# Later output projections in layer 1, an earlier load and another step order in the last job, and thirty matmuls ahead of the first input

## What was changed

Seven edits. In layer 1 every output projection `wo` of a mixer is issued one unit later and the weights of some steps differ. `lp` of the last job is taken from the end of the list of side steps to its start, and writes to a part of the buffer of blocks instead of `pT` (it waits for the last down projection of the job before). In the last stretch the steps `res` (normalised row on ScalarE, then two GpSimd operations for scale and bias) are placed differently among the held gate steps and the transposes, and the steps `tr`, `gt` and `gb` of the last job take turns on eight PSUM banks instead of four. At the start VectorE sets a tile to ones and TensorE runs 30 matmuls on it, whose results are overwritten.

```diff
@@ post_steps
-    if j + 1 < NJ:
+    if j + 2 < NJ:
         out.append((("lp", j + 1), 0))
@@ pre1_steps
-    out += [(("q1", j, cc), 0.9) for cc in range(8)]
-    out += [(("k1", j, m), 0.9) for m in range(2)]
-    out += [(("v1", j, t), 0.7) for t in range(NT)]
+    out += [(("q1", j, cc), 0.8) for cc in range(8)]
+    out += [(("k1", j, m), 0.8) for m in range(2)]
+    out += [(("v1", j, t), 0.5) for t in range(NT)]
...
-        if u > 2:
-            t, half = (u - 3) // 2, (u - 3) % 2
-            out.append((("wo", j, t, half), 0.2))
+        if u > 3:
+            t, half = (u - 4) // 2, (u - 4) % 2
+            out.append((("wo", j, t, half), 0))
...
-            out.append((("sc", j, u, 0), 1.0 if u > 2 else 1.8))
+            out.append((("sc", j, u, 0), 1.0 if u > 3 else 1.8))
...
-    out += [(("wo", j, NT - 1, 0), 1.5), (("nrm", j, 1, NT - 2), 0), (("res", j, 1, 0), 0), (("wo", j, NT - 1, 1), 0.7)]
+    out += [(("wo", j, NT - 2, 1), 1.0), (("rst", j, 1, NT - 2), 0)]
+    out += [(("wo", j, NT - 1, 0), 1.0), (("nrm", j, 1, NT - 2), 0), (("res", j, 1, 0), 0), (("wo", j, NT - 1, 1), 0.7)]
@@ whole_order
-            side = side[1:]
+            side[0] = (("lp", j), 0)
             side, held = side[:-8], side[-8:]
...
-    return out + last[:at] + rows[:2] + held[:4] + rows[2:] + held[4:] + last[at:]
+    out.insert(out.index(("nrm", NJ - 1, 2, 0)) + 1, rows[0])
+    last[at + 4:at + 4] = rows[2:]
+    return out + last[:at] + [rows[1]] + held + last[at:]
@@ build_nc
+        def p_in(j):
+
+            return pT[:].rearrange("p k t -> p (k t)") if j < NJ - 1 else blk(0, 0, 2)
...
+            elif k in ("tr", "gt", "gb") and step[1] == NJ - 1 and (k != "tr" or step[2] == 2):
+                side[step] = turn % 8
+                turn += 1
...
+                pe.wait_ge(S["dve_warm"], 1)
+                for i in range(WARM):
+                    pe.matmul(ps[i % 2][:], lhsT=xnb[:, 0, 0:128], rhs=xnb[:, 0, 128:640], start=True, stop=True)
...
+                dve.memset(xnb[:, 0, 0:640], 1.0).then_inc(S["dve_warm"], 1)
...
-                        if j:
+                        if j == NJ - 1:
+                            if due("pe_dn", N("dn", j - 1, 1, 3, NT - 1)):
+                                pool.wait_ge(S["pe_dn"], N("dn", j - 1, 1, 3, NT - 1))
+                        elif j:
...
-                        pool.dma_start(out=pT[:].rearrange("p k t -> p (k t)"), in_=pt_d[layer, group_of(j)]).then_inc(S["pT"], 16)
+                        pool.dma_start(out=p_in(j), in_=pt_d[layer, group_of(j)]).then_inc(S["pT"], 16)
```

More of the change, by code:

```diff
@@ L387, in ring_plan @@
     return place, behind, first
+WARM = 30
 class Reached:
@@ L403 @@
 PE_SEMS = ["up", "dn", "tr", "gt", "pj", "hp", "gkl", "da", "v", "q", "k", "ra", "ab", "kh", "c1", "c2", "ot", "wo", "q1", "k1", "v1", "sc", "va"]
-DVE_SEMS = ["ini", "cv", "up", "dn", "bst", "mv", "nmr", "nrm", "tr", "gt", "pj", "gb", "hc", "hp", "gkl", "db", "v", "q", "k", "rb", "ab", "sf", "og", "ot",
+DVE_SEMS = ["warm", "ini", "cv", "up", "dn", "bst", "mv", "nmr", "nrm", "tr", "gt", "pj", "gb", "hc", "hp", "gkl", "db", "v", "q", "k", "rb", "ab", "sf", "og", "ot",
             "wo", "q1", "v1", "sc", "vd", "vc", "car"]
@@ L729, in _ @@
                         for k2 in range(2):
-                            ins = pe.matmul(ps[b][:], lhsT=pT[:, k2, tile_of(t)], rhs=wpj[:, half_of(half * 2 + k2)], start=(k2 == 0), stop=(k2 == 1))
+                            ins = pe.matmul(ps[b][:], lhsT=p_in(j)[:, k2 * 512 + t * 128:k2 * 512 + t * 128 + 128], rhs=wpj[:, half_of(half * 2 + k2)], start=(k2 == 0), stop=(k2 == 1))
                         ins.then_inc(S["pe_pj"], 1)
```

## The computation

```python
for i in range(2):
    # i = 0: gated linear attention in chunks of 64; i = 1: sliding-window attention
    mix = gla_mixer(h, ...) if i == 0 else swa_mixer(h, ...)
    h = layer_norm(alpha * h + mix, ln1_g[i], ln1_b[i])
    h = layer_norm(alpha * h + sqrelu_mlp(h, w_up[i], w_down[i]), ln2_g[i], ln2_b[i])
    gate = sigmoid(h @ ple_w_gate[i] + ple_b_gate[i])
    h = h + gate * (p[i] @ ple_w_proj[i])

# swa_mixer, per block of 128 queries, 16 query heads on 4 key/value heads of size 64
qkv = x @ w_qkv + b_qkv
scores = (q @ k_band.T) * hd ** -0.5          # banded, 256 keys per block
pr = exp(scores - m)                          # m holds the sink logit too
out = (pr / denom) @ v_band
return out @ w_out + b_out

# sqrelu_mlp
h = relu(x @ w_up); return (h * h) @ w_down
```

## The kernel as it stood

| what | value |
|---|---|
| time, median of 3 runs | 3216.89 us (3216.33 to 3218.57) |
| profiled execution, its own time | 3232.7 us |
| span of its slowest core (3 of 0 to 7) | 3231.1 us |
| spans of the 8 cores | 3206.9 to 3231.1 us |
| mean granted TensorE clock of core 3 | 0.985 (0.992 or 0.993 on cores 0, 1, 4 to 7) |
| TensorE (PE) busy | 3098.8 us, 96% |
| VectorE (DVE), ScalarE (ACT), GpSimd (POOL) busy | 1501.6, 1556.2, 851.7 us |
| HBM traffic over the span | 210 GB/s |

### One profiled run, no edit

The page is one execution under the profiler, slowest core; times in us unless marked ns, Lnnn a source line. Parts: engine busy times, 40 slices in busy tenths (PEclk is TensorE's granted clock), DMA queues, the critical chain, the costliest instruction groups (busy, mean ns, idle before and its releaser), DMA issues.

```text
span 3231.1 us, 47749 instructions; the slowest of 8 cores (3206.9 to 3231.1 us)
## 1 busy us (share of the span) xinstructions
PE 3098.8 (96%) x15968; PEld 1434.3 (44%) x15968; DVE 1501.6 (46%) x2395; ACT 1556.2 (48%) x2803; POOL 851.7 (26%) x519
## 2 busy tenths in 40 slices
PE   6889999999999999999999999999999999999997
PEld 2444444444444444444444444344444434444443
DVE  3640445445354553545545354553535455453515
ACT  4663345546455464554545445454544535454442
POOL 1330213124131241412305124050412405051222
PEclk9988999999999999999999999999999999999998
DMA  9859876869878798785744836264463626446342
GB/s 289 194 130 188 238 221 153 222 170 239 221 175 219 173 235 228 175 220 167 225 154 144 241 131 220 104 221 152 157 218 137 227 104 221 149 154 215 128 157 82
DMA packets 91342, 597.62 MB, mean 185 GB/s; under 512 B 10496, under 2 KB 11008, under 8 KB 31232
## 3 DMA queue, kind: packets, MB, share of 16 engines
q1 hardware_dynamic: 77184, 498.41, 46.8%
q0 software_dynamic: 13920, 96.15, 17.1%
HBM read 583.18 MB, written 93.85 MB: 210 GB/s over the span
## 4 chain that ended last, share of the span: by engine, by line
PE 81%; DVE 6%; ACT 5%; issue 4%; DMA 2%; POOL 1%; DVEq 0%; ACTq 0%; SPq 0%; POOLq 0%
PE ps L669 25%; PE ps L686 22%; PE ps L895 6%; PE ps L716 6%; PE ps L908 3%; PE ps L781 3%; PE ps L791 3%; PE ps L801 3%; PE ps L701 2%; PE ps L730 1%; DMA lnr_sb<-bor 1%; PE ps L928 1%; PE ps L950 1%; PE ps L918 1%; PE ps L968 1%
## 5 line engine op out<-in xcount | busy, mean ns | idle before, releaser
L669 PE MATMUL ps<-xT,ring 128*128 128x512 bf16 x4096 | 961.1, 384 | 0.7 <-ACT xT L1308 0.4
L686 PE MATMUL ps<-ring,ar 128*128 128x512 bf16 x4096 | 953.3, 382 | 0.1
L669 PEld LDWEIGHTS ps<-xT,ring 128*128 128x128 bf16 x4096 | 399.2, 99 | 469.9 <-issue 56.8
L686 PEld LDWEIGHTS ps<-ring,ar 128*128 128x128 bf16 x4096 | 388.1, 98 | 472.0 <-issue 67.7
L1552 POOL TENSOR_TENSOR h<-h,lnr_sb 128x1024 f32<-128x1024 f32 x128 | 318.1, 2485 | 658.1 <-ACT h L1321 618.3
L1272 ACT ACTIVATE tmpa<-ps 128x512 f32<-128x512 f32 x512 | 302.3, 591 | 375.0 <-PE ps L669 374.7
L1555 POOL TENSOR_TENSOR h<-h,lnr_sb 128x1024 f32<-128x1024 f32 x128 | 315.2, 2463 | 18.9 <-POOL h L1552 0.9
L895 PE MATMUL ps<-ring,xT 128*128 128x512 bf16 x1024 | 240.0, 382 | 42.8 <-DVE xT L1244 36.6
L1003 DVE TENSOR_TENSOR ar<-tmpa,ps 128x512 bf16<-128x512 f32 x128 | 87.9, 686 | 403.5 <-ACT tmpa L1272 403.5
L1276 ACT ACTIVATE ar<-tmpa 128x512 bf16<-128x512 f32 x384 | 241.8, 630 | 37.2 <-ACT tmpa L1272 2.6
L716 PE MATMUL ps<-ring,xT 128*128 128x512 bf16 x1024 | 245.4, 384 | 3.2 <-DVE xT L1043 3.0
(11 more groups left out here) (137 smaller groups left out, 3404.2 us busy)
## 6 DMA issues: line engine op xcount, KB each, us to landing
ring<-wsb SPq DMA_DIRECT2D x354, 1024.0 KB, 7.5
lnr_sb<-lnr POOLq DMA_DIRECT2D x32, 1024.0 KB, 8.6
wsb<-ring SPq DMA_DIRECT2D x26, 1024.0 KB, 14.1
wsb<-ws POOLq DMA_DIRECT2D x23, 1024.0 KB, 15.2
ring<-ws POOLq DMA_DIRECT2D x20, 1024.0 KB, 13.2
h<-x SPq DMA_DIRECT2D x32, 512.0 KB, 16.5
hmid<-h SPq DMA_DIRECT2D x32, 512.0 KB, 8.3
h<-hmid SPq DMA_DIRECT2D x32, 512.0 KB, 12.0
```

What stands on the lines that cost most here:

```text
L669: ins = pe.matmul(ps[b][:], lhsT=wt[:, ((m % 4) * 8 + kc) * 128:((m % 4) * 8 + kc + 1) * 128], rhs=xT[c][:, kc, :], start=(kc == 0), stop= ...
L686: ins = pe.matmul(ps[b][:], lhsT=blk(c, kk)[:, tile_of(t)], rhs=wt[:, half_of(kc)], start=(kk == 0), stop=(kk == 31))
```

## On the chip

Faster: a run takes 1.4% less time than it did.

| | before | after |
|---|---|---|
| lowest and highest of the undisturbed executions | 3216.33 to 3219.05 us | 3171.98 to 3173.37 us |
| ratio | | 0.986 (95% interval 0.9836 to 0.9884) |
| span of core 7 in the profiled execution | 3206.9 us | 3163.1 us |
| first score of layer 1 on core 7, at | 1616.9 us | 1617.6 us |
| from there to the start of the last down projection's last matmul | 1537.3 us | 1501.4 us |

The median of all four executions of the changed kernel is 3438.1 us, because two of them were disturbed (the whole of one die at a clock of 0.83); the ratio leaves these out. The kernel became 45 us faster, by 1.4%. The table takes core 7 in both, since the core that the earlier trace rows show had an extra stretch of lower clock early in the profiled execution before. Its three stretches add up to the whole: +0.7 - 35.9 - 8.6 = -43.8 us. So four fifths of the gain lie in layer 1.

A forecast was written before the change was run, and what follows sets the result against it. The prediction took TensorE, busy for 96% of the span, to bound the kernel. Layer 1, the end and the start were taken off: 3217 - 33 - 12 - 1 = 3171 us, range 3158 to 3189 us.

The forecast's parts named there:

- Layer 1, forecast 33 us: Layer 1: output projection one unit later removes nearly all of 30 waits for the scaled output, 36.6 us; 33 us counted.
- The weights: Layer 1, strongest way to end slower: packed ScalarE and VectorE make eight mixers wait 8 us each, 3235 us; slower 0.03.
- The end, forecast 12 us: Last job: load moved to the front, clock regained, last transposes sooner; 12 us counted.
- the first two terms: Last job: the 7.24 us wait for the gate input's load goes, and some 2 us of clock returns.
- the 3 us for the order and the banks: Last job: rows off ScalarE ahead of held gates, and eight banks for four, start the last transposes about 3 us sooner.
- The clock's 2 us: Last job: the load's pause leaves 16 and 8 matmuls at half clock; some 2 us should return.
- The start, forecast 1 us: Start: 30 early matmuls warm TensorE for the 32 that lose about 2.4 us; 1 us counted, as idle time intervenes.

The follow-up runs named there:

- the layer-1 order alone: The kernel before with only the output projection of layer 1 one unit later and the new step weights: 3178.78 us, ratio 0.9878.

## Review

### Why the prediction came out as it did

The main cause is shown: in layer 1 TensorE stood about 30 times, 36.6 us in all, before an output projection for the scaled attention output, and the projection issued one unit later does not stand there. With the layer-1 order alone the kernel took 0.9878 of its time, 39 us less; the whole change took 45 us.

**Layer 1, forecast 33 us.** The forecast was that one unit more, some 9 us, removes nearly all of these waits of 1 to 2.3 us, with a little left at the last unit of a mixer. The mechanism held: no wait for the scaled output is left, and the distance alone, with the old weights, gave a ratio of 0.9893. The size was a little low: from the first score to the last down projection the changed kernel took 35.9 us less on one and the same core, and 36.0 us less by the medians of the eight cores. On that core TensorE's idle time fell by 32.8 us, from 46.8 to 14.0. The 36.6 us went, and with them 5.1 us at the transposes; in their place came six waits of 1 us each, which the forecast did not have: one unit later the output projection sometimes waits for VectorE to read the attention's denominators out of the PSUM bank that it writes. Two things fit the other 3.1 us, though no run takes them apart. A projection that waited 1.03 us by the list started 1.43 us after the start of the scores before it, and one that did not wait 0.33 us after: a stop costs 1.10 us, 0.07 more than listed, or 2 us for thirty. And behind one wait of 2.27 us the next 16 matmuls took 2.55 and 2.96 us for eight each, where eight at full clock take 1.89, which is 1.7 us.

**The weights.** The forecast had them as the danger of a slower kernel, by waits of 8 us per mixer elsewhere. With them alone the kernel was slower, by 0.26%, but at the old place: the quicker pace brings the projection nearer to its input, 49.7 us of waits instead of 36.6. Other waits shrank, so that the idle time in layer 1 grew by 5.8 us only, on one core; 11.4 us more came from slower matmuls behind the longest waits. Behind the later projection the new weights help instead, by 7 us of the layer's stretch (medians 1509.0 and 1502.3 us), as the waits of the transposes shrink from 5.9 to 0.8 us.

**The end, forecast 12 us, the step that failed in size.** The forecast put 7.24 us on the load, 2 us on clock and 3 us on transposes that would start sooner. By the medians of the eight cores the stretch behind the last down projection became 7.4 us shorter (8.6 on core 7). The early load alone shortened it by 9.1 us, which is the first two terms, and all edits of the last job by 8.8; the 3 us for the order and the banks are missing. (The whole change shows less than the 8.8 because the last gate's first 16 matmuls ran slowly on five of its eight cores, and on three where the last job's edits stood alone.) The clock's 2 us came from the eight matmuls behind the load's wait, 3.62 us before and 1.89 with the early load alone. The 16 that took 5.22 us, which the forecast named with them, stand ahead of that wait and behind another, of 2.96 us; with the early load alone they took 4.5 to 6.5 us. The last gate's first matmul came 20.0 us behind the last down projection's last matmul, against 18.9 before, on core 7. VectorE shows the reason: in that stretch its busy time grew from 15.7 to 18.2 us, and its idle time fell from 3.1 to 1.7. The wait of 2.34 us that it had for ScalarE's sigmoid before is gone, as the forecast had it, and two costs took its place. First, the cut takes the last eight steps of the list, and since `lp` left that list, these are eight gate steps instead of seven: VectorE does five gate additions behind the last down projection instead of four. Second, in the new order GpSimd's first work on a normalised row starts before VectorE has come to its last normalised tile. VectorE on core 7 before (start us, length us), and below it GpSimd:

```profile
3157.55 0.80 DVE L1032 TENSOR_SCALAR xnb<-h,mv,rstd 128x1024 bf16<-128x1024 f32 x1
...
3158.87 0.68 DVE L1065 SCALAR_TENSOR_TENSOR fbuf<-fbuf,ps 128x512 f32<-128x512 f32 x1
3159.65 0.69 DVE L1070 SCALAR_TENSOR_TENSOR h<-fbuf,h 128x512 f32<-128x512 f32 x1
...
3163.28 0.69 DVE L1065 SCALAR_TENSOR_TENSOR fbuf<-fbuf,ps 128x512 f32<-128x512 f32 x1 [2.34 <-ACT fbuf L1327]
3164.07 1.53 DVE L1070 SCALAR_TENSOR_TENSOR h<-fbuf,h 128x512 f32<-128x512 f32 x1
```

```profile
3160.19 2.37 POOL L1552 TENSOR_TENSOR h<-h,lnr_sb 128x1024 f32<-128x1024 f32 x1 [31.38 <-ACT h L1321]
```

and after:

```profile
3123.36 2.03 DVE L1049 TENSOR_SCALAR xnb<-h,mv,rstd 128x1024 bf16<-128x1024 f32 x1
3125.32 0.67 DVE L1082 SCALAR_TENSOR_TENSOR fbuf<-fbuf,ps 128x512 f32<-128x512 f32 x1
3126.09 2.05 DVE L1087 SCALAR_TENSOR_TENSOR h<-fbuf,h 128x512 f32<-128x512 f32 x1
```

```profile
3122.51 2.33 POOL L1572 TENSOR_TENSOR h<-h,lnr_sb 128x1024 f32<-128x1024 f32 x1 [28.48 <-ACT h L1338]
3124.98 2.61 POOL L1575 TENSOR_TENSOR h<-h,lnr_sb 128x1024 f32<-128x1024 f32 x1
```

With GpSimd at work the tile takes 2.03 us instead of 0.80 and the sum of two SBUF operands 2.05 instead of 0.69, while the operation that has one operand in PSUM stays at 0.67. Both slow operations end 0.55 us after the GpSimd operation that was at work when they began. The Trainium skill, in "SBUF — State Buffer", section "SBUF: two separate sides", states that VectorE and GpSimd share a port pair under an exclusive lock, which VectorE wants for 2-port modes and, beside a GpSimd operation that reads SBUF, for two SBUF inputs; these durations agree. GpSimd slowed the additions before the change too: behind the last down projection the four took 0.69, 1.53, 1.46 and 2.05 us, 5.7 in all, and after it the five take 6.3. So the tile costs VectorE 1.23 us more, and the fifth gate step 0.67 us and some 0.6 us of additions, 2.5 us in all; TensorE waits 2.48 and 2.16 us among the held gates. That these two ate the 3 us is read from the traces; no run took either away alone, and none tried the eight banks without the new order.

**The start, forecast 1 us.** The forecast doubted that TensorE's warmth would outlast the pause ahead of the first 32 matmuls in a row, and it did not. The 30 matmuls ended at 10 to 12 us and the first real ones came 4 to 6.5 us later, with a second pause of 4.42 us ahead of the 32. With the 30 matmuls as the only edit the ratio was 0.9993, and its interval (0.9982 to 1.0004) holds both zero and the 1 us; the 32 took 8.6 to 9.9 us over the eight cores, against 8.7 to 10.0 before and some 7.1 at full clock (an estimate from 24 that took 5.34 us). In the changed kernel the granted clock was at its lower level, 1.2 GHz, when the 32 matmuls began. Core 7 of the changed kernel (stretch, its length, PE busy and matmuls, granted clock, share and GB/s of the DMA engines):

```profile
16.00:24.00 8.00, 2.52 (x12) 0.50 0.98 324
24.00:27.00 3.00, 3.00 (x8) 0.50 1.03 355
27.00:30.00 3.00, 3.00 (x14) 0.88 1.00 350
```

The Trainium skill says in "TensorE: Matmul & The Clock Gate", section "What's actually happening", that the throttled state is the default and activity releases it; the trace agrees, with 0.50 behind the pause, 0.88 once the matmuls run again, and 1.89 us for the eight behind the 32.

The total, 3172 to 3173 us against a forecast of 3171, came out so close partly by luck: a term some 4 us too high at the end met one 3 us too low in layer 1, and the 1 us at the start is too small for these runs to show. Measured alone, the layer-1 order, the edits of the last job and the 30 matmuls were worth 39, 9 and 2 us, 50 together; the intervals of the ratios, 4 to 8 us either way, are wide enough for the 45 of the whole.

### What to carry to other kernels

Where a woven order puts a matmul right behind an elementwise chain, look for the short wait that repeats: here one of about a microsecond, thirty times, was worth more than the single gap of 7 us, and one more unit of distance removed it. Retune the pace only after that, as the same pace was a loss at the old distance. A load in the in-order queue of an engine that also computes should stand ahead of that engine's last work; that was worth 9 us here. When a step leaves a list, look at what counts the list's last entries: here one more gate step was held back than before. Warm-up matmuls with a pause of 4 us behind them gave nothing that a run shows; whether they help when real ones follow at once was not tried.

### What the runs showed of the hardware

With the new weights of the steps alone, 24 waits of 1.03 to 1.40 us in layer 1 left TensorE's clock at 2.4 GHz on one core: the next eight matmuls took 1.89 us. Of the eight waits of 1.98 to 3.24 us, six were followed by 16 matmuls that took 1.7 to 3.0 us longer than at full clock, 12.8 us in all, and two, the shortest and the longest, by none that were slower. So the length of a stop did not tell by itself what it cost.

With GpSimd at work on SBUF beside it, VectorE's normalised tile took 2.03 us instead of 0.80, and an addition of two SBUF operands 1.45 to 2.05 us instead of 0.69.
